# A streaming encoder layer on one Trainium2 core: the border between mixer and second feed-forward block reordered, its plain jobs interleaved by halves

### Which function is being tuned?

```python
def rms_norm(x, g):
    x32 = x.astype(jnp.float32)
    y = x32 * lax.rsqrt(jnp.mean(x32 * x32, axis=-1, keepdims=True) + EPS)
    return (y * g.astype(jnp.float32)).astype(x.dtype)

def swiglu_half(x, pre_g, w_gate, w_up, w_down, post_g):
    h = rms_norm(x, pre_g)
    u = jax.nn.silu(h @ w_gate) * (h @ w_up)
    return x + 0.5 * rms_norm(u @ w_down, post_g)

def run_layer(x, pos, token_mix, ff1, mix, ff2):
    x = swiglu_half(x, *ff1)
    ...
    x = x + rms_norm(merged @ w_out, mix_post_g)
    x = swiglu_half(x, *ff2)
    return x, new_state
```

### Which lines change?

At the border the products of the last row of Y are added on VectorE to the running sums TF, so TensorE sums two tiles instead of four; the first `keep_busy` is new and the one ahead of the second spread has 3 calls instead of 8. ScalarE copies the second factor from PSUM to RB in SBUF, and the rows of h read RB. On VectorE `plain_low(1, 0)` and the scaling and update of rows 4 to 7 move between and behind the first rows of h. In the second block TensorE computes the first halves of both plain jobs, then the second halves, and the counts at which weight slots and job 0 are free follow this order. On VectorE `low_raw` of job 2 now stands ahead of `finish_job_dve` of job 0, `low_late_sums` right behind it, and on ScalarE `th_hi(P4)` stands behind the weights. Not shown in the diff: the transpose of N0R in the mixer counts on the semaphore c0_T (waited for at 2) instead of one of its own.

```diff
--- before.py
+++ after.py
@@ -340,7 +340,7 @@
...
         pres = stages("pre", 3, hi=(KD + 4, KD, KD + 4), lo=(KD + 4, KD, KD + 4), sq=(0, KD, KD), summed=(0, KD - 1, 1),
-                      sum=(0, 1, 1), root=1, inv=1, spread=1, hf=(KD, 0, KD), th=(4, 0, 4))
+                      sum=(0, 1, 1), root=1, inv=1, spread=(1, 1, 2), hf=(KD, 0, KD), th=(4, 0, 4))
         pre, fpre = pres[1], pres[0::2]
@@ -443,17 +443,14 @@
...
             frame_sums(PAIR[:, 1], POST_SUM, False, True).then_inc(e["sum"].sem, 1)
-            pe.wait_ge(e["y_copy"].sem, KD - 1 + e["y_copy"].base)
-            pe.wait_ge(*n["sq"].at(KD - 1))
-            frame_sums(TF[:, 0], CROSS_SUM, True, False)
+            keep_busy(1, 1)
             pe.wait_ge(e["y_copy"].sem, KD + e["y_copy"].base)
...
             spread(MIX_SPREAD).then_inc(e["spread"].sem, 1)
-            frame_sums(TF[:, 1], OWN_SUM, True, False)
             pe.wait_ge(*n["sq"].at(KD))
-            frame_sums(TRIG[:, 0], CROSS_SUM, False, True)
-            frame_sums(TRIG[:, 1], OWN_SUM, False, True).then_inc(n["sum"].sem, 1)
-            keep_busy(1, 8)
+            frame_sums(TF[:, 0], CROSS_SUM, True, True)
+            frame_sums(TF[:, 1], OWN_SUM, True, True).then_inc(n["sum"].sem, 1)
+            keep_busy(1, 3)
             pre_spread_pe(pe, n)
@@ -484,6 +481,10 @@
...
 
+        def new_factor_act(act, n):
+            act.wait_ge(*n["spread"].at(1))
+            nc.scalar.activation(RB[:], spread_at(PRE_SPREAD), ACT.Copy).then_inc(n["spread"].sem, 1)
+
         def border_dve(dve, e, f, n, gain):
@@ -495,34 +496,42 @@
...
                 g = GROW[gain] + k
-                nc.vector.scalar_tensor_tensor(out=HF[:, k], in0=X[:, k], scalar=GCOLS[:, g:g + 1], in1=spread_at(PRE_SPREAD),
+                nc.vector.scalar_tensor_tensor(out=HF[:, k], in0=X[:, k], scalar=GCOLS[:, g:g + 1], in1=RB[:],
                                                op0=ALU.mult, op1=ALU.mult).then_inc(n["hf"].sem, 1)
...
             nc.vector.reciprocal(INV[:], ROOT[:]).then_inc(e["inv"].sem, 1)
-            plain_low(dve, f, 1, 0)
+            dve.wait_ge(*n["sq"].at(KD - 1))
+            nc.vector.tensor_tensor(TF[:, 0], TF[:, 0], TRIG[:, 0], ALU.add)
+            nc.vector.tensor_tensor(TF[:, 1], TF[:, 1], TRIG[:, 1], ALU.add).then_inc(n["sq"].sem, 1)
             dve.wait_ge(e["spread"].sem, 1 + e["spread"].base)
             scaled(0)
-            for k in range(1, 4):
+            for k in range(1, 3):
                 scaled(k)
...
             new_mean(dve, n)
+            scaled(3)
+            pre_dve(dve, n)
+            updated(2)
             scaled(4)
             updated(3)
-            pre_dve(dve, n)
-            scaled(5)
-            updated(4)
-            updated(5)
-            dve.wait_ge(*n["spread"].at(1))
+            dve.wait_ge(*n["spread"].at(2))
             factor(0)
             factor(1)
-            for k in range(2, KD):
-                h_lo(dve, n, k - 2)
-                if k in (5, 6):
-                    scaled(k + 1)
-                    updated(k + 1)
+            h_lo(dve, n, 0)
+            factor(2)
+            h_lo(dve, n, 1)
+            factor(3)
+            h_lo(dve, n, 2)
+            h_lo(dve, n, 3)
+            for k in range(5, KD):
+                scaled(k)
+            plain_low(dve, f, 1, 0)
+            for k in range(4, KD):
+                updated(k)
                 factor(k)
-            h_lo(dve, n, KD - 2)
+                if k > 4:
+                    h_lo(dve, n, k - 1)
             h_lo(dve, n, KD - 1)
@@ -715,15 +724,14 @@
...
 
-        def plain_pe(pe, f, e, r):
-
-            for half in range(2):
+        def plain_pe(pe, f, e, r, halves_):
+
+            for half in halves_:
                 pe.wait_ge(*f["w_hi"].at(2 * r + half + 1))
...
                 for k in range(4):
-                    if r == 0:
-                        pe.wait_ge(*e["hi"].at(4 * half + k + 1))
-                        pe.wait_ge(*e["lo"].at(4 * half + k + 1))
+                    pe.wait_ge(*e["hi"].at(4 * half + k + 1))
+                    pe.wait_ge(*e["lo"].at(4 * half + k + 1))
                     for row in range(2):
@@ -738,10 +746,14 @@
...
         def ffn_pe(pe, f, e):
-            for r in range(NPLAIN):
-                if r and f is ff[0]:
-                    pe.wait_ge(g_half, 2)
-                plain_pe(pe, f, e, r)
+            if f is ff[0]:
+                plain_pe(pe, f, e, 0, (0, 1))
+                pe.wait_ge(g_half, 2)
+                plain_pe(pe, f, e, 1, (0, 1))
+            else:
+                for half in range(2):
+                    for r in range(NPLAIN):
+                        plain_pe(pe, f, e, r, (half,))
             product_pe(pe, f, e, NPLAIN, P1)
@@ -779,7 +791,7 @@
...
             if r == NPLAIN:
-                act.wait_ge(*f["used"].at((1, 2, 2, 3, 3, 4, 4)[i]))
+                act.wait_ge(*f["used"].at((1, 2, 2, 3, 3, 4, 4)[i] if f is ff[0] else (1, 3, 3, 2, 2, 4, 4)[i]))
             else:
@@ -959,12 +971,16 @@
...
 
+        def plain_done(f, r):
+
+            return 4 if r else (2 if f is ff[0] else 3)
+
         def finish_job_act(act, f, r):
...
             if kind == "g":
-                act.wait_ge(*f["used"].at(2 * r + 2 if r < NPLAIN else nth_product(r, P3)))
+                act.wait_ge(*f["used"].at(plain_done(f, r) if r < NPLAIN else nth_product(r, P3)))
                 if x:
@@ -978,6 +994,8 @@
...
             nc.scalar.activation(WARM[:], EPSC[:], ACT.Silu)
+            if f is ff[1]:
+                new_factor_act(act, e)
             if f is ff[0]:
@@ -996,9 +1014,12 @@
...
             weight_hi(act, f, NPLAIN, P5)
-            th_hi(act, f, e, P4)
+            if f is ff[0]:
+                th_hi(act, f, e, P4)
             weight_hi(act, f, NPLAIN, P4)
             weight_hi(act, f, NPLAIN, P3)
+            if f is ff[1]:
+                th_hi(act, f, e, P4)
             for r, (kind, x, q) in enumerate(JOBS):
@@ -1101,11 +1122,16 @@
...
                                            op1=ALU.subtract).then_inc(e["th"].sem, 1)
+            if f is ff[1]:
+                low_raw(dve, f, NPLAIN)
             finish_job_dve(dve, f, 0)
+            if f is ff[1]:
+                low_late_sums(dve, f, NPLAIN)
             th_lo(dve, e, P5)
             th_lo(dve, e, P4)
-            low_raw(dve, f, NPLAIN)
-            low_late_sums(dve, f, NPLAIN)
+            if f is ff[0]:
+                low_raw(dve, f, NPLAIN)
+                low_late_sums(dve, f, NPLAIN)
 
@@ -2523,7 +2549,10 @@
...
                 last = nc.vector.tensor_tensor(own, Y[:, m], Y[:, m], ALU.mult)
-                if 0 < m < KD - 1:
+                if m == KD - 1:
+                    settle(dve, "dve", dve_step, last)
+                    break
+                if m:
                     settle(dve, "dve", dve_step, last)
...
                     last = nc.vector.tensor_tensor(TF[:, 1], TF[:, 1], own, ALU.add)
```

More of the change, by code:

```diff
@@ L1950, in build @@
                    "tri", "wgt", "o_T", "os", "sq", "var", "root", "hn", "h_T", "mf", "hi", "lo", "vw", "qw", "st_T",
-                   "st_c", "st_v", "sig", "state_out", "nm_out", "nb1_in", "nb2_in", "nb3_in", "n0_T")
+                   "st_c", "st_v", "sig", "state_out", "nm_out", "nb1_in", "nb2_in", "nb3_in")
         DOFF = {0: 0, 1: 512, 3: 896, 2: 1024, 4: 1280}
@@ L2062, in mix2_pe @@
             pe.wait_ge(m2["nb"], 1)
-            nc.tensor.transpose(PS[:, 3, HT:HT + MH], N0R[:], IDENT[0:MH, 0:MH]).then_inc(m2["n0_T"], 1)
+            nc.tensor.transpose(PS[:, 3, HT:HT + MH], N0R[:], IDENT[0:MH, 0:MH]).then_inc(m2["c0_T"], 1)
             pe.wait_ge(m2["c0_c"], 1)
@@ L2113, in mix2_act @@
             nc.scalar.activation(C0T[:, :, 0:P], PS[:, 7, :].rearrange("p (h v) -> p h v", h=MH), ACT.Copy)
-            act.wait_ge(m2["n0_T"], 1)
+            act.wait_ge(m2["c0_T"], 2)
             for i in range(2):
```

### What did one profiled run look like?

How to read it: one execution, slowest core, us unless ns; L and a number is a source line. 1 busy time by engine, 2 the same in 40 slices (tenths; PEclk the granted TensorE clock), 3 DMA queues, 4 the chain that set the end, 5 groups by cost and what they waited for, 6 DMA issues and landing times.

```text
span 1205.3 us, 22072 instructions
## 1 busy us (share of the span) xinstructions
PE 1171.3 (97%) x8426; PEld 1112.3 (92%) x8426; DVE 949.6 (79%) x1431; ACT 631.4 (52%) x1239; POOL 96.1 (8%) x128
## 2 busy tenths in 40 slices
PE   8999999999999999999989999999999999999997
PEld 7999999999998799999976778979999999999986
DVE  7998999899999845644337663689989999899986
ACT  6666655565656423232246543426566555555565
POOL 2000000000000002624025000200000000000000
PEclk9999999999999999999999999999999999999999
DMA  8225224323324421423210101214143233223332
GB/s 263 71 70 141 71 80 122 90 79 102 92 88 149 105 53 53 104 62 80 81 56 15 40 1 31 76 36 149 56 135 91 79 101 102 88 88 106 88 131 80
DMA packets 162822, 105.63 MB, mean 88 GB/s; under 512 B 16983, under 2 KB 160428, under 8 KB 162208
## 3 DMA queue, kind: packets, MB, share of 16 engines
q1 hardware_dynamic: 161344, 101.50, 29.0%
q0 software_dynamic: 1360, 2.74, 0.8%
q10 hardware_dynamic: 16, 0.00, 0.0%
HBM read 95.95 MB, written 8.28 MB: 86 GB/s over the span
## 4 chain that ended last, share of the span: by engine, by line
PE 87%; DVE 8%; issue 2%; ACT 2%; DMA 1%; POOL 0%; DVEq 0%; SPq 0%; ACTq 0%; POOLq 0%
PE PS L692 53%; PE PS L392 18%; PE PS L734 3%; PE PS L2360 2%; PE PS L2317 2%; PE PS L410 2%; PE PS L2346 1%; PE PS L438 1%; PE PS L2020 1%; PE PS L1662 1%; PE PS L424 1%; ACT WQ_HI L793 1%; DVE SB L840 1%; DMA RAWP<-in_ff_w_up 1%; DVE DW L2182 1%
## 5 line engine op out<-in xcount | busy, mean ns | idle before, releaser
L692 PE MATMUL PS<-HHI,WQ_HI 128*128 128x288 f32 x1120 | 331.4, 296 | 0.0
L692 PE MATMUL PS<-HLO,WQ_HI 128*128 128x288 f32 x1120 | 330.4, 295 | 0.0
L692 PE MATMUL PS<-HHI,WQ_LO 128*128 128x288 f32 x1120 | 329.3, 294 | 0.0
L793 ACT ACTIVATE WQ_HI<-SB 128x512 fp32r<-128x512 f32 (+2 forms) x288 | 164.0, 571 | 102.6 <-DVE SB L840 50.8
L692 PEld LDWEIGHTS PS<-HHI,WQ_LO 128*128 128x128 f32 x1120 | 210.9, 188 | 0.0
L692 PEld LDWEIGHTS PS<-HLO,WQ_HI 128*128 128x128 f32 x1120 | 210.3, 188 | 0.0
L692 PEld LDWEIGHTS PS<-HHI,WQ_HI 128*128 128x128 f32 x1120 | 209.9, 187 | 0.2 <-issue 0.2
L692 PE MATMUL PS<-UHI,WQ_HI 128*128 128x288 f32 x616 | 183.7, 298 | 7.8 <-DVE ULO L906 2.9
L692 PE MATMUL PS<-ULO,WQ_HI 128*128 128x288 f32 x616 | 181.6, 295 | 0.0
L692 PE MATMUL PS<-UHI,WQ_LO 128*128 128x288 f32 x616 | 181.2, 294 | 0.0
L793 ACT ACTIVATE WQ_HI<-RAWP 128x512 fp32r<-128x512 f32 (+2 forms) x216 | 121.7, 563 | 26.7 <-PE PS L692 23.5
(11 more groups left out here) (398 smaller groups left out, 2124.4 us busy)
## 6 DMA issues: line engine op xcount, KB each, us to landing
RAWP<-in_ff_w_gate SPq DMA_DIRECT2D x44, 512.0 KB, 4.1
RAWP<-in_ff_w_up SPq DMA_DIRECT2D x44, 512.0 KB, 5.3
RAWP<-in_ff_w_down SPq DMA_DIRECT2D x24, 768.0 KB, 4.4
RAW<-in_w_in SPq DMA_DIRECT2D x21, 512.0 KB, 3.8
x_spill<-X SPq DMA_DIRECT2D x2, 2304.0 KB, 9.7
XOLD<-x_spill SPq DMA_DIRECT2D x2, 2304.0 KB, 9.6
RAWP<-in_ff_w_down SPq DMA_DIRECT2D x8, 512.0 KB, 3.4
RAW<-in_w_out SPq DMA_DIRECT2D x8, 512.0 KB, 4.0
```

The lines of the kernel that those rows point to most:

```text
L692: last = nc.tensor.matmul(PS[:, bank, 0:HT], w, h, start=i in (P1, P7, P2) and k == 0 and s == 0, stop=k == n - 1 and s == 2, skip_group_c ...
L793: nc.scalar.activation(wide(WQ_HI[:, i], n), src, ACT.Copy).then_inc(f["w_hi"].sem, 1)
```

### How long did it take before?

| | |
|---|---|
| median of 3 runs | 1206.49 us |
| the profiled execution | 1207.06 us, span 1205.3 us |
| TensorE (PE) busy | 1171.3 us, 97% |
| VectorE (DVE) busy | 949.6 us, 79% |
| ScalarE (ACT) busy | 631.4 us, 52% |
| chain that ended last | PE 87%, DVE 8%, issue 2%, ACT 2%, DMA 1% |
| PE, DVE busy in 800 to 815 us | 13.56 us, 13.23 us of 15 |
| PE, DVE busy in 815 to 831 us | 16.00 us, 15.66 us of 16 |

### What was predicted before the run?

TensorE is 97% busy, but VectorE's order sets the pace at the border. Of 3.7 us gained there, VectorE leaves 0.7 to 0.9; P1 gains 1.2, of which about 0.9 remain: 1205.6 us, range 1203.3 to 1208.4.

### Did it help?

Run time stayed within half a per cent, up by 0.2%.

The changed kernel took 1208.56 us (median of 13 executions, 1206.67 to 1209.82) beside 1206.2 us for the kernel before (1204.31 to 1208.46): ratio 1.002, 95% interval 1.0012 to 1.0027. It is 2.4 us slower. The profiled execution took 1208.55 us with a span of 1206.7 us.

A forecast was written before the change was run, and what follows sets the result against it.

The forecast's parts named there:

- The border gets shorter by 3.7 us: Border into the second feed-forward block: first row of h near 798.0 us, 3.7 us earlier; plain jobs end near 826.5.
- VectorE does not hand the gain on: Behind the second spread: VectorE takes over 3.2 us of work, perhaps 0.4 back; its chain reaches job 2 0.7 to 0.9 earlier.
- P1 waits for job 0's result: Start of job 2: VectorE forms low_raw (1.14 us) first, so P1 starts at 830.4 instead of 831.6, gaining 1.2 us.
- The clock stays at full speed through the idle: Ahead of P1 in job 2: TensorE idles about 4 us, and the forecast time counts no loss from its granted clock.
- the strongest way to a slower kernel: Clock falls in the 4 us idle, matmuls start every 0.27 instead of 0.13 us: 1209.5 us; slower given 0.14.

### Why was the prediction wrong?

The prediction was 1205.6 us with a small gain of 0.9 us, range 1203.3 to 1208.4; measured were 1208.56 us, 2.4 us slower than before. The main cause of the slowdown is TensorE's clock: the change lets TensorE run out of work for 4.83 us ahead of the first product (P1) of job 2, the first job behind the plain ones, the granted clock falls from 1.00 to 0.50, and the matmuls behind the gap start every 0.24 us instead of every 0.13. With unread matmuls put into that gap, and nothing else altered, the clock stayed at 1.00 behind it and the kernel took 1206.32 us, level with the kernel before on that chip (1206.1 us, ratio 1.0, interval 0.9991 to 1.0009).

- *The border gets shorter by 3.7 us.* Right: the first row of h started at 797.97 us instead of 801.67 (forecast 798.0), the first plain product at 800.44 instead of 804.14, and the plain jobs ended at 826.3 (forecast 826.5) instead of 831.6. Computing both jobs by halves took away the waits as forecast: TensorE was idle 0.2 us in that stretch instead of 1.4.
- *VectorE does not hand the gain on.* Right, and stronger than forecast. The prediction left its list 0.7 to 0.9 us of lead at job 2; it kept 0.1 us (829.28 instead of 829.38). Two terms were off. Reading the second factor from SBUF was to save 0.4 us and saved nothing: one row of h and the next operation start 0.73 us apart, 0.72 with the factor in PSUM. And an operation followed at once by one that reads its result costs 0.79 us to the next start, not 0.67: the new order has four such pairs (an update and its row of h), the old one two (a scaling and its update). The Trainium skill, page "VectorE: DVE Perf Modes", section "Mode 2×_2P — use both read ports for one tensor", says that float32 operations on two tensors stay at one result per cycle while reading from SBUF instead of PSUM speeds up those on one tensor; the 0.73 beside 0.72 us agrees.
- *P1 waits for job 0's result, which VectorE now forms behind the low part of job 2's weights (`low_raw`).* Right in kind: P1 started at 831.31 us (forecast 830.4, before 831.60). With the old order of the two operations P1 came 1.14 us sooner; the kernel still took 1207.05 us beside 1206.1 us before, as the matmuls behind the gap were slow all the same. The gain that was to be 1.2 us at this point was 0.3.
- *The clock stays at full speed through the idle.* This is the step that failed. The prediction saw about 4 us of idle coming and named the fall of the clock as the strongest way to a slower kernel, with 1209.5 us, but gave a slower kernel only 0.14. The fall showed in both traces of the changed kernel, and costs 1.9 us in one (53.10 us instead of 51.22 from the start of P1 to ScalarE's copy SNQ near 883 us, behind which both kernels take the same time to the end) and 2.9 us in the other (54.08). Staying at full speed had no row behind it. In the kernel before the longest wait of TensorE is 2.35 us, ahead of the first matmul of the launch; behind that the longest is 1.43 us. And its clock did not even hold through all of those: in the mixer it fell to 0.50 from about 615.6 to 619.0 us, where TensorE works in short pieces and no wait ahead of the fall is longer than 1.06 us. A gap of 4 us, almost three times as long as any that the kernel before has in its course, should have been taken as the likely loss, not as the rival. The Trainium skill, page "TensorE: Matmul & The Clock Gate", section "What's actually happening", says that half speed is the state of rest and that activity has to keep the clock up, and that its check runs freely beside the kernel, so that the same program is hit differently from run to run; both traces agree (the clock fell about 2 us into the gap in one and about 4.2 us into it in the other).
- *Sum.* 0.3 us gained up to P1 and 1.9 to 2.9 us lost behind it make 1.6 to 2.6 us, which is what the two traces show up to the next-to-last gate jobs; from there to the end nothing changed. The medians differ by 2.4 us in the first comparison and by 1.6 us in a later one.

Only two executions of the changed kernel have a trace, but the mean granted clock over each whole execution says that the loss is the rule. A fall to 0.50 of 6.8 us, as both traces have it, takes 0.0028 off the mean clock of a 1206 us span (an estimate); the median over 13 executions of the changed kernel is 0.995 and over 11 later ones 0.995 too, that of the kernel before 0.998 on one chip and 0.997 on the other. Of 24 executions of the changed kernel none is above 0.997, of the 48 of the kernel before whose clock was recorded beside the experiments none is below 0.996.

What stays open is where the clock falls when the gap is split. With job 0's result formed early instead, TensorE's idle became gaps of 1.16, 0.60 and 2.11 us, and the kernel took 1207.88 us, 1.8 us more than the kernel before, at a mean clock of 0.995; with the first and the last of these gaps filled, on another chip, it took 1205.95 us, 0.5 us less than the kernel before, at 0.998. That the clock falls in or behind those short gaps is thus inferred from the means and from what filling does; the one trace of the unfilled kernel has the clock at 1.00 there.

### What carries over to other kernels?

Moving work so that TensorE finishes a stage sooner pays only if the engine that releases the next stage gets sooner too: follow that engine's list up to the release, with every operation that moved behind the stage's start, before counting a gain. Where TensorE now arrives first, write down how long it will stand idle and what the clock does then; a gap longer than any in the profile that kept the clock at 1.00 is a likely cost of its own, and a shorter one isn't free for that: look in the same trace for stretches below 1.00 and for the waits ahead of them. Unread matmuls in the gap are the cheap test: if the time falls with the other engines untouched and the trace shows 1.00 behind the gap, it was the clock.

### What did the runs show of the hardware?

- After an idle of 3.69 us the clock fell only when matmuls had been running again: the 1.1 us from P1's start at 830.86 to 832.0 us were at 1.00, the two stretches of 2 us behind them at 0.59 and 0.56. A gap's price lies behind the gap, and matmuls at full pace right after it do not show that it was harmless.
- The same gap of 4.83 us cost 4.0 us of work at half clock in one execution and 6.2 us in another, so one profile does not size this loss. The clock was low for 6.8 us both times; what differed is how much of that lay in the idle.
- The clock also falls without a long gap. In six of the seven traces it fell to 0.50 once or twice between 612 and 632 us, in the mixer, where TensorE works in short pieces and no wait is longer than 1.22 us. The two traces of the changed kernel differ in this: one has a fall there, the other stays at 1.00 over the same work. A wait of 1.43 us near 366 us was followed by a fall (stretches at 0.59 and 0.55 from 368 to 372 us) in one trace and by none in the other six. With no fall ahead of it the border began at 786.35 us, with one at 788.03 to 788.76, with two at 789.45 to 790.30: much of what differs between executions of this kernel is the clock.
- Gaps of 1.16, 0.60 and 2.11 us within 11 us went with a mean clock of 0.995, against 0.998 for the kernel before on that chip; with 2.7 us of unread matmuls in them it was 0.998, against 0.997 on the other chip. The Trainium skill, page "TensorE: Matmul & The Clock Gate", section "A second HAM failure mode: psum-queue depth-cycling", tells of a kernel whose frequent short idles made the clock swing; the falls among the short waits of the mixer agree. In the gaps behind the border no trace of this case caught one.
